# Between the layers: GpSimd adds the residual, the norm's roots lie in PSUM

## What was changed

Between the layers VectorE only multiplies `fT` by the root and signals `f_scaled`; GpSimd waits for that and adds `fT` to `hT`, in the same groups of one or two blocks (six groups in the first half, five in the second). The roots of this norm are written to PSUM banks 6 and 7 instead of `rb`. The same norm at the end of the last layer stays as it was. The semaphore of the mask's load is merged into another one to make room for the new one.

```diff
--- before.py
+++ after.py
@@ -43,6 +43,7 @@
     LAG = 4
 
     TOGETHER = [(0, 1), (1, 2), (2, 4), (4, 6), (6, 8)]
+    FIRST_HALF = [(0, 1), (1, 2), (2, 3), (3, 4), (4, 6), (6, 8)]
 
     FIRST = (slice(0, KT // 2), slice(KT // 2, KT))
 
@@ -388,7 +389,7 @@
             return i // 2, slice((i % 2) * P, (i % 2 + 1) * P)
 
         names = (
-            "const_loaded mask_loaded row_loaded early_loaded adt_loaded rope_reloaded x0_loaded x1_loaded x2_loaded "
+            "const_loaded f_scaled row_loaded early_loaded adt_loaded rope_reloaded x0_loaded x1_loaded x2_loaded "
             "x3_loaded x4_loaded first_loaded slab0_loaded slab1_loaded dst0_loaded dst1_loaded dst0_stored dst1_stored tail_stored "
             "state_stored y_stored a_stored a_loaded xq_stored x_loaded "
 
@@ -518,7 +519,7 @@
             sp.dma_start(cf[:], c_f32).then_inc(s["const_loaded"], 16)
             sp.dma_start(wba[:], w_ba).then_inc(s["early_loaded"], 16)
             sp.dma_start(rope[:], c_rope).then_inc(s["early_loaded"], 16)
-            sp.dma_start(mask[:], c_mask).then_inc(s["mask_loaded"], 16)
+            sp.dma_start(mask[:], c_mask).then_inc(s["adt_loaded"], 16)
             sp.dma_start(histT[:], conv_hist).then_inc(s["early_loaded"], 16)
             for l in range(DEPTH):
                 for n in range(SLABS):
@@ -597,7 +598,7 @@
 
                 def masked_step(i):
                     if i == 0:
-                        pool.wait_ge(s["mask_loaded"], 16)
+                        pool.wait_ge(s["adt_loaded"], (2 * DEPTH + 1) * 16)
                         pool.wait_ge(s["xq_stored"], (l + 1) * 32)
                     mk = mask[:, 0:1, :].unsqueeze(1).to_broadcast([P, 2, 2, P])
                     to = T[:, i].rearrange("p (c a) n -> p c a n", c=2)
@@ -658,6 +659,10 @@
                     for a in range(2):
                         pool.wait_ge(s[f"dst{a}_stored"], 16 * (l + 1) * 8)
                     pool.dma_start(rope[:], c_rope).then_inc(s["rope_reloaded"], 16)
+                    for a in range(2):
+                        for k0, k1 in FIRST_HALF if a == 0 else TOGETHER:
+                            pool.wait_ge(s["f_scaled"], l * HN + a * KT + k1)
+                            nc.gpsimd.tensor_tensor(hT[:, k0:k1, a], hT[:, k0:k1, a], fT[:, k0:k1, a], ALU.add).then_inc(s["h_ready"], k1 - k0)
 
         @block.tensor
         def _(pe):
@@ -1332,7 +1337,7 @@
                     to = sqh[:, k % 2] if a is None else sqh[:, k % 2, a]
                     A(to, src, ACT.Square).then_inc(s["sq_ready" if n % 2 else "xsq_ready"], 2 if a is None else 1)
 
-                def root_mean(n, a, l=l):
+                def root_mean(n, a, l=l, root=None):
                     T0 = l * TILES
                     if n % 2 == 0:
                         act.wait_ge(s["x_sums"], nth_norm(l, n) + nth(l, n, KT - 1, a))
@@ -1342,7 +1347,7 @@
                         for u in range(2):
                             act.wait_ge(s[f"tile_free{u}"], (T0 + (32 if n == 1 else T_DN)) // 2)
                     step(A(rb[:, a], PS[:, 4 + a, 0:HC], ACT.Ln, scale=1.0 / D, bias=EPS))
-                    A(rb[:, a], rb[:, a], ACT.Exp, scale=-0.5).then_inc(s["rb_ready"], 1)
+                    A(rb[:, a] if root is None else root, rb[:, a], ACT.Exp, scale=-0.5).then_inc(s["rb_ready"], 1)
 
                 def round_x(n, k, a, l=l):
 
@@ -1496,7 +1501,7 @@
                     if t == 6:
                         act.wait_ge(s["gate_pre"], l + 1)
                         if l == 0:
-                            act.wait_ge(s["adt_loaded"], DEPTH * 32)
+                            act.wait_ge(s["adt_loaded"], (2 * DEPTH + 1) * 16)
                         A(gb[:], ga[:, :, 0:H], ACT.Exp, scale=-1.0)
                         A(adt[:, l, 1, :], adt[:, l, 1, :], ACT.Exp)
                         step(A(gs[:], gs[:], ACT.Exp, scale=-1.0))
@@ -1830,7 +1835,7 @@
                 weigh(3, KT - 2, fT[:, KT - 2])
                 weigh(3, KT - 1, fT[:, KT - 1, 0], 0)
                 if l + 1 < DEPTH:
-                    root_mean(3, 0)
+                    root_mean(3, 0, root=PS[:, 6, 0:HC])
                     hi(G0 + SLABS)
                     round_x(0, 0, 0, l + 1)
                     square_x(0, 0, 0, l + 1)
@@ -1846,7 +1851,7 @@
                         round_x(0, k, 0, l + 1)
                         square_x(0, k - 1, 0, l + 1)
                         if k == 5:
-                            root_mean(3, 1)
+                            root_mean(3, 1, root=PS[:, 7, 0:HC])
                     square_x(0, KT - 1, 0, l + 1)
                     hi(G0 + SLABS + 2)
                     second_x(0, l + 1)
@@ -1905,6 +1910,9 @@
                     dve.wait_ge(s["f_ready" if n == 3 else "m_ready"], l * HN + nth(l, n, k1 - 1, a))
                     at_ = k0 // H * H
                     src = fT[:, k0:k1, a] if n == 3 else (mT1 if at_ else mT0)[:, k0 - at_:k1 - at_, a]
+                    if n == 3 and l + 1 < DEPTH:
+                        V.tensor_tensor(src, src, PS[:, 6 + a:7 + a, 0:HC].to_broadcast([P, k1 - k0, HC]), ALU.mult).then_inc(s["f_scaled"], k1 - k0)
+                        return
                     step(V.tensor_tensor(src, src, rb[:, a:a + 1].to_broadcast([P, k1 - k0, HC]), ALU.mult))
                     V.tensor_tensor(hT[:, k0:k1, a], hT[:, k0:k1, a], src, ALU.add).then_inc(s["h_ready"], k1 - k0)
                     dve.wait_ge(s["h_ready"], nth_norm(l, n) + a * KT + k1)
@@ -2118,7 +2126,7 @@
                         step.go(V.tensor_copy(places, flat2(rD[:, 0:H]).rearrange("p (u j) -> p j u", j=4)))
                         dve.wait_ge(s["bad_done"], l + 1)
                         if l == 0:
-                            dve.wait_ge(s["adt_loaded"], DEPTH * 32)
+                            dve.wait_ge(s["adt_loaded"], (2 * DEPTH + 1) * 16)
                         step.go(V.tensor_copy(ga[:, 0:NC, :].rearrange("p c h -> p (c h)"), PS[:, 7, B_BA:B_BA + NC * 2 * H]))
                         step(V.tensor_copy(ga[:, NC:NG, :].rearrange("p c h -> p (c h)"), PS[:, 6, 0:NB * 2 * H]))
                         step(V.tensor_tensor(ga[:, :, H:2 * H], ga[:, :, H:2 * H], adt[:, l, 0, :].unsqueeze(1).to_broadcast([P, NG, H]), ALU.add))
@@ -2576,7 +2584,7 @@
                 dve.wait_ge(s["half_done"], (l + 1) * SPLIT)
                 V.tensor_copy(fT[:, KT - 1, 0], PS[:, 2, 0:HC]).then_inc(s["half_free"], 1)
                 dve.wait_ge(s["half_free"], (l + 1) * SPLIT)
-                for k0, k1 in (*TOGETHER[:2], (2, 3), (3, 4), *TOGETHER[3:]):
+                for k0, k1 in FIRST_HALF:
                     new_h(3, k0, k1, 0)
                     if k0 == 0:
                         lo(G0 + SLABS)
```

## What the kernel has to compute

```python
for l in range(DEPTH):                                  # DEPTH = 2
    m = mixer(rmsnorm(h, norm_mix_pre[l]), ...)
    h = h + rmsnorm(m, norm_mix_post[l])
    f = swiglu(rmsnorm(h, norm_ffn_pre[l]), w_gate_up[l], w_down[l])
    h = h + rmsnorm(f, norm_ffn_post[l])                # the sum between the layers

def rmsnorm(x, w):
    return x * rsqrt(mean(x * x, axis=-1, keepdims=True) + 1e-6) * w
```

## Where the time went without the edit

| what | before |
|---|---|
| median of 3 runs | 1384.03 us (1383.95 to 1384.6) |
| the profiled execution, time / span | 1382.82 us / 1381.0 us |
| granted TensorE clock, mean | 0.997 |
| TensorE busy | 1361.7 us (99%) |
| VectorE busy | 1039.5 us (75%) |
| ScalarE busy | 634.9 us (46%) |
| GpSimd busy | 100.6 us (7%) |

### Its profile

One profiled execution on the slowest core, in us unless ns is written; L12 is line 12 of the kernel. 1 busy time (PEld: TensorE's weight loads), 2 busy tenths in 40 slices (PEclk: granted clock), 3 DMA queues, 4 the chain that ended last, 5 costly groups with the idle time before them and its releaser, 6 DMA issues.

```text
span 1381.0 us, 29088 instructions
## 1 busy us (share of the span) xinstructions
PE 1361.7 (99%) x12172; PEld 1339.7 (97%) x12172; DVE 1039.5 (75%) x1675; ACT 634.9 (46%) x1230; POOL 100.6 (7%) x141
## 2 busy tenths in 40 slices
PE   9999999999999999999999999999999999999997
PEld 8999999999999999999989999999999999999996
DVE  7746896867998898754586558958789989886545
ACT  5235554557544455422442364545575445454221
POOL 0001211000000000011000012110000000000110
PEclk9999999999999999999999999999999999999998
DMA  5322233122323232345413313321222323233542
GB/s 210 112 103 77 73 116 113 32 68 92 104 98 117 96 111 104 121 164 182 131 62 112 115 55 95 108 94 40 75 92 93 123 92 114 101 108 123 174 177 93
DMA packets 67491, 147.46 MB, mean 107 GB/s; under 512 B 20128, under 2 KB 23584, under 8 KB 67360
## 3 DMA queue, kind: packets, MB, share of 16 engines
q1 hardware_dynamic: 59248, 119.37, 25.9%
q0 software_dynamic: 7824, 25.70, 5.3%
q10 hardware_dynamic: 288, 0.52, 0.1%
HBM read 132.79 MB, written 12.78 MB: 105 GB/s over the span
## 4 chain that ended last, share of the span: by engine, by line
PE 88%; DVE 8%; ACT 1%; issue 1%; DMA 1%; SPq 0%; DVEq 0%; ACTq 0%
PE PS L669 48%; PE PS L1224 8%; PE PS L1225 8%; PE PS L1226 8%; PE PS L675 5%; DVE Wl L1871 1%; DVE hT L1909 1%; DVE Xl L1888 1%; DVE mT L1908 1%; PE PS L863 1%; DVE conv L1998 1%; PE PS L1190 1%; PE PS L847 1%; PE PS L835 1%; PE PS L1009 1%
## 5 line engine op out<-in xcount | busy, mean ns | idle before, releaser
L1303 ACT ACTIVATE Wh<-stage 128x1024 fp32r<-128x1024 f32 x143 | 151.1, 1058 | 327.2 <-PE PS L669 300.1
L669 PE MATMUL PS<-Xh,Wh 128*128 128x260 f32 x1376 | 285.3, 288 | 2.3 <-DVE Wl L1933 1.6
L669 PE MATMUL PS<-Xh,Wl 128*128 128x260 f32 x1376 | 277.0, 283 | 0.0
L669 PE MATMUL PS<-Xl,Wh 128*128 128x260 f32 x1376 | 276.5, 282 | 0.0
L1871 DVE TENSOR_TENSOR Wl<-stage,Wh 128x1024 fp32r<-128x1024 f32 x143 | 174.6, 1222 | 105.4 <-ACT Wh L1303 104.6
L669 PEld LDWEIGHTS PS<-Xh,Wh 128*128 128x128 f32 x1376 | 211.4, 189 | 5.6 <-DVE Wl L1933 2.0
L669 PEld LDWEIGHTS PS<-Xh,Wl 128*128 128x128 f32 x1376 | 211.8, 188 | 0.0
L669 PEld LDWEIGHTS PS<-Xl,Wh 128*128 128x128 f32 x1376 | 211.7, 188 | 0.0
L1224 PE MATMUL PS<-XU,hiA 128*128 128x260 f32 x448 | 126.8, 283 | 0.0
L1224 PE MATMUL PS<-XU,hiB 128*128 128x260 f32 x448 | 126.8, 283 | 0.0
L1225 PE MATMUL PS<-XU,hiB 128*128 128x260 f32 x448 | 126.6, 283 | 0.0
(11 more groups left out here) (384 smaller groups left out, 2865.7 us busy)
## 6 DMA issues: line engine op xcount, KB each, us to landing
stage<-w_slabs SPq DMA_DIRECT2D x143, 512.0 KB, 3.3
raw<-w_slabs SPq DMA_DIRECT2D x136, 256.0 KB, 2.7
dst<-state_ret POOLq DMA_DIRECT2D x32, 256.0 KB, 3.3
dst<-state_gdn POOLq DMA_DIRECT2D x32, 256.0 KB, 3.9
out_gdn_sample<-dst POOLq DMA_DIRECT2D x16, 256.0 KB, 2.9
out_ret_sample<-dst POOLq DMA_DIRECT2D x16, 256.0 KB, 3.2
hT<-x_t SPq DMA_DIRECT2D x3, 520.0 KB, 6.5
out_y_t<-hT SPq DMA_DIRECT2D x3, 520.0 KB, 3.1
```

Source lines behind the costliest of these rows:

```text
L669: ins = mm(pj(slot)[:, a], w[:, ws, pos, :], x[:, a, :], start=first and w is Wh and x is xh, stop=last and w is Wl)
L1303: A(Wh[:, G % NW], stage[:, G % NS], ACT.Copy).then_inc(s["hi_split"], 1)
```

## A guess before measuring

TensorE was taken as the bound, at 99% of the span. Three longer second-half turns (2.5 to 5 us) and the first half (about 1.7 us) gave about +5 us: 1389.0 us, range 1387.0 to 1391.5 us.

## Measured

Run time stayed within half a per cent, up by 0.18%.

The changed kernel took 1386.45 us (median of 20 runs, 1384.52 to 1387.5) against 1383.99 us before (20 runs): 2.46 us longer, ratio 1.0018 with a 95% interval of 1.0013 to 1.0024.

A forecast was written before the change was run, and what follows sets the result against it.

The forecast's parts named there:

- Little can be won, since TensorE is fed block by block: Between the layers TensorE gets its blocks one by one and lost only 0.96 us to one wait, leaving little gain.
- What VectorE saves becomes waiting: Between the layers VectorE's saved additions, 0.70 us per pair, become waiting, since products are not put ahead of the rests.
- One turn takes 2.48 us, just TensorE's own pace: Before the change, product, addition, rounding and rest loop between the layers in 2.48 us per pair, matching TensorE's pace.
- The sum of the delays: Between the layers, 2.5 to 5 us from second-half turns and about 1.7 from the first half; about +5 us expected.
- A turn of 3.3 to 4.2 us: Second-half loop with GpSimd adding a pair in 1.5 to 2.4 us: each turn 0.8 to 1.7 us longer.
- the forecast's reason for the faster rows: GpSimd should run near its faster rows, within 0.73 to 1.21 us per 128x256, because VectorE mostly waits during pair additions.
- The first half gives about 1.7 us: The first half between the layers has two pairs, partly hidden behind TensorE's last tile, and adds about 1.7 us.
- The last rest comes 4.2 to 7 us later, and TensorE with it: At the end of the second half the last rest, and TensorE with it, comes some 4.2 to 7 us later.
- The strongest way to no slowdown: GpSimd's additions run well under their shortest row and early products end TensorE's 0.96 us wait: 1383.3 us.

## Looking back

### Why the direction was right and the size wrong

**Main cause, shown.** The kernel went from 1383.99 to 1386.45 us because GpSimd's addition of a pair of blocks took 1.42 us where VectorE's took 0.70, and it stands in a serial loop: product on VectorE, addition, rounding on ScalarE, rest on VectorE, and only then the next product. One turn went from 2.48 to 3.23 us; three such turns follow each other in the second half, and TensorE waited for each of them. The stretch between the layers, from VectorE's copy of the last down tile's first half to TensorE's matmuls with the gate weights, grew from 30.76 to 32.97 us, 2.21 of the 2.46 us that the kernel lost. With VectorE adding again and all else of the change kept, the stretch was 30.74 us and the kernel took 1383.69 us. With GpSimd adding all sixteen half blocks, but the products made one group earlier, the stretch was 29.90 us and the kernel took 1383.4 us. So it is not GpSimd's speed by itself, but that speed inside a loop whose next product is not made ahead.

**"Little can be won, since TensorE is fed block by block": right.** Even with the products ahead, the stretch became only 0.86 us shorter than before the change.

**"What VectorE saves becomes waiting": right.** VectorE had 6.2 us less work and TensorE got its rests later; ahead of the rests in question VectorE sat idle for 1.74 us.

**"One turn takes 2.48 us, just TensorE's own pace": nearly.** Where no wait shows, TensorE took less: in the first half before the change its sums of squares began at 688.67 and, two blocks later, at 690.99 us, 2.32 us apart. So before the change the loop, not TensorE, set the pace of the second half, by 0.16 us a pair.

**The sum of the delays failed: +5 us forecast, 2.46 measured.** The forecast took 1.7 us from the first half and the rest from three turns, some 3.3 us, and passed all of it on to TensorE. The rests were 0.68 us late from the first half and 2.25 us from the turns, and some 0.7 us of this never reached TensorE. The three steps one by one:

**"A turn of 3.3 to 4.2 us": too long, the first mis-sized term.** The estimate took GpSimd's time from additions of 128x256 elsewhere in the kernel, 0.73 to 1.21 us, and gave a pair 1.5 to 2.4 us. Here a single block took 0.74 us at best and a pair in the loop 1.42: the lowest of those rows was the right one. That VectorE mostly waits during these additions, the forecast's reason for the faster rows, held only in part: each began while a rest on VectorE still ran, and the two pair additions that began without one took 1.29 and 1.30 us (last section below). The turn was 3.23 us, and three turns gave 3 x 0.75 = 2.25 us, not up to 5.

**"The first half gives about 1.7 us": the second mis-sized term.** Its delay of the second half's first rest was 695.41 - 694.73 = 0.68 us (0.11 us of it because this execution reached the stretch that much later). It came in two steps on TensorE: a wait of 0.78 instead of 0.31 us for the rest of a weight tile, which ScalarE rounded only behind a block that waited for GpSimd's addition, and some 0.2 us more ahead of its sum at 692.87 us, for the rest of a block that GpSimd had added. With GpSimd adding the first half alone the stretch grew by 0.64 us, and with the second half alone by 1.55 us; together 2.19.

**"The last rest comes 4.2 to 7 us later, and TensorE with it": wrong in both parts.** (The forecast's own terms add up to 4.2 to 6.7.) The last rest came 705.83 - 702.89 = 2.94 us later, and TensorE only some 2.2 us. Behind "TensorE with it" lies a misread row: before the change the sum of squares at 703.44 us, taken to stand ahead of the last block, stood ahead of the seventh; the last began at 704.59 us, 1.2 us after the last rest was done. On the seventh block's rest too TensorE had time in hand, 0.78 us before the change and 0.05 us after it, and the forecast put this at nothing. Before the change TensorE waited for the second block of the second half. After it the wait is for the rest of the first block of each pair; the second block's rest no longer has an addition ahead of it, and its sum begins 0.24 us earlier. So about 0.7 us of the two added delays, 0.68 + 2.25 = 2.93 us, never reached TensorE.

**The strongest way to no slowdown** named additions well below GpSimd's shortest row, together with products early enough to end TensorE's 0.96 us wait. The additions were not that short: 0.74 us for 260 columns against 0.73 for 256. The products made ahead of the rests, which the forecast said the change lacks, brought the time back.

### What to carry to other kernels

Before work is moved to an idle but slower engine, write down the loop in program order: if the fast engine's next step waits for something that hangs on the moved work, the whole difference in duration lengthens each turn (here by 0.75 us), and the saved busy time turns into waiting. Move the next turn's independent step ahead of that wait in the same edit; here it made a loss of 2.2 us into none. And count the consumer's instructions before a row is called the last one: the time between a producer's end and its consumer's start is slack that comes off the sum.

### What the runs showed of the hardware that was not expected

In these traces a VectorE operation with two SBUF inputs that begins while GpSimd adds (two SBUF inputs too) waits until that addition is done. In the changed kernel, timeline of GpSimd and VectorE:
```profile
685.98 0.48 DVE L1893 SCALAR_TENSOR_TENSOR Xl<-hT,prm,Xh 128x260 fp32r<-128x260 f32 x1
686.14 0.93 POOL L665 TENSOR_TENSOR hT<-hT,fT 128x260 f32<-128x260 f32 x1 [3.11 <-DVE fT L1914]
686.38 0.69 DVE L1914 TENSOR_TENSOR fT<-fT,PS 128x520 f32<-128x520 f32 x1
687.21 1.29 POOL L665 TENSOR_TENSOR hT<-hT,fT 128x520 f32<-128x520 f32 x1
687.65 1.14 DVE L1893 SCALAR_TENSOR_TENSOR Xl<-hT,prm,Xh 128x260 fp32r<-128x260 f32 x1 [0.58 <-ACT Xh L1359]
```
The rest at 687.65 took 1.14 us, elsewhere 0.49, and ended at 688.79, 0.29 us after the addition of a pair at 687.21 (688.50). With the products made one group ahead the two overlap more often. There a rest of a weight tile, 1.23 us otherwise, took 1.77, and a rest of a block took 0.91 and ended at 698.64, 0.28 us after GpSimd's additions (698.36):
```profile
685.19 1.82 POOL L665 TENSOR_TENSOR hT<-hT,fT 128x260 f32<-128x260 f32 x2 [1.50 <-DVE fT L1914]
685.43 0.41 DVE L1914 TENSOR_TENSOR fT<-fT,PS 128x260 f32<-128x260 f32 x1
...
686.33 1.77 DVE L1876 TENSOR_TENSOR Wl<-stage,Wh 128x1024 fp32r<-128x1024 f32 x1
```
```profile
696.36 2.00 POOL L665 TENSOR_TENSOR hT<-hT,fT 128x260 f32<-128x260 f32 x2
...
697.73 0.91 DVE L1893 SCALAR_TENSOR_TENSOR Xl<-hT,prm,Xh 128x260 fp32r<-128x260 f32 x1 [1.22 <-ACT Xh L1359]
```
The products, whose root comes from PSUM, were not stretched in the same overlaps (0.69 and 0.41 us). What they would have lost with the roots in SBUF was not run.

It holds the other way too. The addition of one block at 686.14 began while the rest at 685.98 ran and took 0.93 us; one that began with VectorE idle, at 678.93, took 0.74. The pair at 687.21 began with no such rest running and took 1.29 us, as did one with the products ahead (1.30, at 697.05); in the second half of the changed kernel each pair's addition began some 0.22 us into a rest, as at 699.66 and 699.88, and took 1.41 or 1.42. So some 0.12 us of each turn is this blocking, an estimate from these rows.

The Trainium skill, page "SBUF — State Buffer", section "Who interferes with whom", says that a VectorE instruction with two SBUF inputs contends with a GpSimd instruction that reads SBUF, one with at most one SBUF input (outside certain modes) doesn't, and that the later of the two is blocked, not slowed. The rows above agree: 1.14 and 0.91 us against 0.49 for the rests, 0.93 against 0.74 for the addition that came later than a rest, no difference for the products.
